# Rows of x fetched from pair 2 on, and two more units in the ring of expert weights

**Profiler page.** One profiled execution on the slowest core, in us unless ns is written; L12 is line 12 of the kernel. 1 busy time (PEld: TensorE's weight loads), 2 busy tenths in 40 slices (PEclk: granted clock), 3 DMA queues, 4 the chain that ended last, 5 costly groups with the idle time before them and its releaser, 6 DMA issues.

```text
span 759.3 us, 11754 instructions
## 1 busy us (share of the span) xinstructions
PE 735.1 (97%) x4992; PEld 563.4 (74%) x4992; DVE 412.4 (54%) x572; ACT 271.4 (36%) x371; POOL 164.0 (22%) x105
## 2 busy tenths in 40 slices
PE   8999999999999999999999999999999999999994
PEld 6998998999987644443489999989999875444441
DVE  5677556655475723353485745656554854243344
ACT  3564545534342111111256354455353320111112
POOL 2987693000020001000000349900001100100000
PEclk9999999999999999999999999999999999999998
DMA  8736674343389559999616366643436896599961
GB/s 332 293 125 197 206 243 169 112 142 136 124 375 346 209 222 386 421 421 421 261 60 261 141 193 243 213 149 112 162 116 263 315 379 247 215 415 416 423 263 57
DMA packets 30102, 185.70 MB, mean 245 GB/s; under 512 B 3992, under 2 KB 4576, under 8 KB 9440
## 3 DMA queue, kind: packets, MB, share of 16 engines
q1 hardware_dynamic: 24768, 173.03, 59.1%
q10 hardware_dynamic: 4128, 7.70, 3.0%
q0 software_dynamic: 1152, 4.19, 1.4%
HBM read 178.28 MB, written 3.15 MB: 239 GB/s over the span
## 4 chain that ended last, share of the span: by engine, by line
PE 82%; DVE 7%; POOL 5%; ACT 2%; DMA 2%; issue 1%; DVEq 0%; POOLq 0%; SPq 0%; ACTq 0%
PE ps L1832 15%; PE ps L1435 14%; PE ps L1437 13%; PE ps L1436 13%; PE ps L1875 8%; PE ps L1665 3%; PE ps L1800 2%; PE ps L1551 2%; PE ps L1890 2%; DVE w_lo L904 2%; PE ps L1891 2%; PE ps L1674 1%; POOL full_turns L809 1%; PE ps L1853 1%; POOL tables L810 1%
## 5 line engine op out<-in xcount | busy, mean ns | idle before, releaser
L904 DVE TENSOR_TENSOR w_lo<-raw,w_hi 128x2048 fp32r<-128x2048 f32 x68 | 155.8, 2297 | 75.2 <-ACT w_hi L500 74.8
L1435 PE MATMUL ps<-hT_hi,w_lo 128*128 128x256 f32 x640 | 184.3, 288 | 0.0
L1437 PE MATMUL ps<-hT_hi,w_hi 128*128 128x256 f32 x640 | 181.0, 283 | 0.0
L1436 PE MATMUL ps<-hT_lo,w_hi 128*128 128x256 f32 x640 | 180.9, 283 | 0.0
L500 ACT ACTIVATE w_hi<-raw 128x2048 fp32r<-128x2048 f32 x68 | 121.0, 1785 | 165.6 <-PE ps L1437 153.4
L1435 PEld LDWEIGHTS ps<-hT_hi,w_lo 128*128 128x128 f32 x640 | 122.0, 191 | 3.5 <-issue 3.1
L1436 PEld LDWEIGHTS ps<-hT_lo,w_hi 128*128 128x128 f32 x640 | 122.1, 191 | 0.2
L1437 PEld LDWEIGHTS ps<-hT_hi,w_hi 128*128 128x128 f32 x640 | 122.1, 191 | 0.0
L1832 PE MATMUL ps<-ring,xg 128*64 128x512 f32 x512 | 113.8, 594 | 2.3 <-issue 2.3
L1832 PEld LDWEIGHTS ps<-ring,xg 128*64 128x64 f32 x512 | 36.6, 137 | 73.2 <-issue 72.4
L1326 DVE TENSOR_TENSOR xt<-xt,ps 128x512 f32<-128x512 f32 x64 | 39.6, 681 | 82.8 <-PE ps L1891 82.8
(11 more groups left out here) (263 smaller groups left out, 1279.3 us busy)
## 6 DMA issues: line engine op xcount, KB each, us to landing
ring<-moe_weights SPq DMA_DIRECT2D x96, 1024.0 KB, 12.9
raw<-mix_weights SPq DMA_DIRECT2D x64, 1024.0 KB, 5.0
x_rows<-xt ACTq DMA_DIRECT2D x4, 512.0 KB
raw<-mix_weights SPq DMA_DIRECT2D x4, 384.0 KB, 4.5
cst<-constants ACTq DMA_DIRECT2D x1, 1099.0 KB, 5.6
xt<-x SPq DMA_DIRECT2D x2, 512.0 KB, 4.8
raw<-mix_weights SPq DMA_DIRECT2D x2, 512.0 KB, 14.3
out<-hn SPq DMA_DIRECT2D x2, 512.0 KB, 2.7
```

Of the source, the lines that this page charges most:

```text
L904: dve.tensor_tensor(lo[:, 0:width], raw[:, u % RAW_SLOTS, 0:width], hi[:, 0:width].bitcast(F32), ALU.subtract).then_inc(split_lo, 1)
L1435: pe.matmul(out_, lhs[1], rhs[0], start=start, stop=False, **kw)
L1436: pe.matmul(out_, lhs[0], rhs[1], start=False, stop=False, **kw)
L1437: return pe.matmul(out_, lhs[0], rhs[0], start=False, stop=stop, **kw)
```

**Starting point.**

| what | value |
|---|---|
| time, median of 3 | 764.49 us (762.63 to 765.18) |
| profiled execution, its own time | 761.1 us |
| its span | 759.3 us |
| TensorE busy | 735.1 us (97% of the span) |
| VectorE busy | 412.4 us (54%) |
| ScalarE busy | 271.4 us (36%) |
| GpSimd busy | 164.0 us (22%) |
| bytes moved by DMA | 185.70 MB, 245 GB/s over the span |
| chain that ended last | TensorE 82%, VectorE 7%, GpSimd 5% |

**Computes.**

```python
h = rmsnorm(x, g_ffn[l])
group = argmax(h @ w_group_router + b_group)          # 1 of 4 groups
top_logit, top_i = top_k(expert_logits_in_group, 2)   # 2 of its 4 experts
weights = p_group * softmax(top_logit)
hid = silu(h @ w_gate[e]) * (h @ w_up[e])             # for every expert e
x = x + sum_e combine[:, e] * (hid @ w_down[e])
```

**Patch.** Only the first group of four experts is still gathered by matmuls. Pairs 2 to 7 are fetched as rows, two pairs more than before. The second buffer of gathered tokens (`hh_at`) and the memory of `xhi` (`hn_at`) become places 15 and 16 of the ring; the load of unit 16 waits until the last gather has read `xhi`. `place_weights`, from which the row numbers come, moves between the two halves of pair 0's gate and up, and the fetches no longer wait for the second gather. The rows of pair 2 are turned between the halves of pair 0's down. `count_passes` on VectorE moves behind the row numbers. The filler matmul reads constants and has 384 columns in place of 512, since its old operand now lies in the ring. The branches for `BY_ROWS` and the DRAM tensor `y_rows` are deleted.

```diff
-RING = 15
-BY_ROWS = 0
-FETCHED = 4
+RING = 17
+FETCHED = 2
...
-    xg = [place("xg0", [P, CHUNKS, 4 * CAP], F32, hTf_at)[0], place("xg1", [P, CHUNKS, 4 * CAP], F32, hh_at)[0]]
+    xg, _ = place("xg", [P, CHUNKS, 4 * CAP], F32, hTf_at)
...
+    places += [hh_at, hn_at]
...
+                elif v == 16:
+                    sp.wait_ge(fill_full, layer * N_FILLS + FILL_INDEX["gather0_3"] + 1)
...
-                if FETCHED == 4:
-                    pool.wait_ge(fill_full, layer * N_FILLS + FILL_INDEX["gather1_3"] + 1)
+                pool.wait_ge(fill_full, layer * N_FILLS + FILL_INDEX["gather0_3"] + 1)
                 for q in range(FETCHED, PAIRS):
...
-                    count_passes()
                     bank_ = filled("weights")
...
                     dve.sem_inc(indices_ready, 1)
+                    count_passes()
...
             def keep_busy(n):
                 for _ in range(n):
-                    pe.matmul(ps[:, 4, :], m_hi[:, 0, 0:P], m_hi[:, 0:2, :].rearrange("p a b -> p (a b)"),
+                    pe.matmul(ps[:, 4, 0:3 * P], exact("ones"), exact_cst[:, :, :].rearrange("p a b -> p (a b)"),
                               start=True, stop=True)
...
                     for p in range(PAIRS):
-                        gate_up(p)
                         if p == 0:
+                            gate_up(p, (0,))
                             pe.wait_ge(tokw_ready, layer + 1)
                             pe.wait_ge(sel_ready, r * GROUPS + GROUPS)
                             place_weights()
+                            gate_up(p, (1,))
+                        else:
+                            gate_up(p)
...
-                        if FETCHED <= p + 1 < PAIRS:
+                        if FETCHED < p + 1 < PAIRS:
                             turn_rows(p + 1)
...
-                        if p >= 1:
+                        if p == 1:
+                            down(p - 1, (0,))
+                            turn_rows(p + 1)
+                            down(p - 1, (1,))
+                        elif p >= 1:
                             down(p - 1)
-                        if p < 2 < FETCHED:
-                            for b in range(2):
-                                gather(1, 2 * p + b)
```

More of the change, by code:

```diff
@@ L71 @@
 for _p in range(PAIRS):
-    FILLS += [f"scatter{_p - 2}_{i}" for i in range(4)] if _p >= BY_ROWS + 2 else []
+    FILLS += [f"scatter{_p - 2}_{i}" for i in range(4)] if _p >= 2 else []
     FILLS += [f"rows{_p + 1}_{_b}" for _b in range(2)] if FETCHED <= _p + 1 < PAIRS else []
-    FILLS += [f"gather1_{2 * _p + _b}" for _b in range(2)] if _p < 2 < FETCHED else []
 FILLS += [f"scatter{_p}_{i}" for _p in (PAIRS - 2, PAIRS - 1) for i in range(4)]
@@ L120 @@
                   ("group", 16),
-                  ("quarters", GROUPS + EXPERTS), ("ids", 2), ("base", 16), ("by_rows", 16)):
+                  ("quarters", GROUPS + EXPERTS), ("ids", 2)):
     CONST[_name] = (_at, _at + _n)
@@ L135, with build @@
 ACT_LAYER_STEPS = 2
-def build(nc, x, positions, mix_weights, moe_weights, params, g_final, constants, out, x_rows, y_rows):
+def build(nc, x, positions, mix_weights, moe_weights, params, g_final, constants, out, x_rows):
     import concourse.bass as bass
@@ L226, in build @@
     by_place = [place(f"rows{i}", [P, D_MODEL], F32, gates_at + i * 4096)[0] for i in range(2)]
-    back = [place(f"back{i}", [P, D_MODEL], F32, at)[0]
-            for i, at in enumerate((hn_at, hn_at + 4096, hTf_at, hTf_at + 4096))]
-    y_out = [place(f"y_out{i}", [P, D_MODEL], F32, gates_at + 8192 + i * 4096)[0] for i in range(2)]
     x_again, _ = place("x_again", [P, TILES, D_MODEL], F32, hh_at)
@@ L248, in build @@
     token_of, _ = place("token_of", [P, PAIRS], U32)
-    row_of, _ = place("row_of", [P, 2, TILES], U32)
     slot_of, _ = place("slot_of", [P, TILES, EXPERTS])
@@ L374, in build @@
         rows_landed = [sem(f"rows_landed{i}") for i in range(2)]
-        y_staged, y_stored = sem("y_staged"), [sem(f"y_stored{i}") for i in range(2)]
-        back_landed, back_added = [sem(f"back_landed{t}") for t in range(TILES)], sem("back_added")
         x_back = [sem(f"x_back{i}") for i in range(DEPTH)]
@@ L413, in extra_passes @@
             return total, mine
[L415 to L421, removed]
         def fill_bank(name):
@@ L522, in _ @@
             act.dma_start(x_rows[SEQ:SEQ + 1, :].rearrange("a (b n) -> (a b) n", b=4), zero_row).then_inc(rows_stored, 16)
-            act.dma_start(y_rows[BY_ROWS * P:BY_ROWS * P + 1, :].rearrange("a (b n) -> (a b) n", b=4), zero_row
-                          ).then_inc(rows_stored, 16)
             act.dma_start(pos_i[:, :], positions.broadcast_to([P, SEQ])).then_inc(pos_landed, 16)
@@ L600, in _ @@
                     act.activation(tables[:, :, :], tables[:, :, :], ACT.Sin).then_inc(tables_ready, 1)
-                act.wait_ge(rows_stored, 32)
+                act.wait_ge(rows_stored, 16)
                 copy("kr", kr[0:MLA_QK, :], pj("kr")[0:MLA_QK, 0:SEQ])
@@ L710, in turned @@
                         act.activation(hidT[:, :, :], HT, ACT.Copy).then_inc(hidT_ready, 1)
-                        if p >= BY_ROWS:
-                            act.wait_ge(selt_full, scatters(r, p) + 1)
-                            act.activation(selT[:, :, :], SELT, ACT.Copy).then_inc(selT_ready, 1)
+                        act.wait_ge(selt_full, r * PAIRS + p + 1)
+                        act.activation(selT[:, :, :], SELT, ACT.Copy).then_inc(selT_ready, 1)
                     def high_y(p):
-                        if 0 < BY_ROWS == p:
-                            act.wait_ge(y_stored[0], stores(r, 0))
                         act.wait_ge(y_half_full, r * PAIRS + p + 1)
@@ L721, in high_y @@
                         act.activation(y_hi[:, 512:1024], Y[:, 512:1024], ACT.Copy).then_inc(y_hi_ready, 1)
[L723 to L731, removed]
                     act.wait_ge(scomb_ready, r + 1)
@@ L737, in one_pass @@
                         turned(p - 1)
-                        (store_y if p - 1 < BY_ROWS else high_y)(p - 1)
+                        high_y(p - 1)
                     more = extra_passes(act, layer)
@@ L855, in _ @@
                 norm_rstd(layer * 2 + 1)
-                pool.wait_ge(rows_stored, 32 + 16 * TILES * (layer + 1))
-                pool.wait_ge(indices_ready, (1 + (BY_ROWS > 0)) * layer + 1)
-                if FETCHED == 4:
-                    pool.wait_ge(fill_full, layer * N_FILLS + FILL_INDEX["gather1_3"] + 1)
+                pool.wait_ge(rows_stored, 16 + 16 * TILES * (layer + 1))
+                pool.wait_ge(indices_ready, layer + 1)
+                pool.wait_ge(fill_full, layer * N_FILLS + FILL_INDEX["gather0_3"] + 1)
                 for q in range(FETCHED, PAIRS):
@@ L867, in _ @@
                                             ).then_inc(rows_landed[q % 2], 16)
[L868 to L878, removed]
                 norm_rstd(layer * 2 + 2)
@@ L1226, in token_weights @@
                     dve.tensor_tensor(tokw[:, :, :, 0], r1[:, :, :], r2[:, :, :], ALU.add).then_inc(tokw_ready, 1)
[L1228 to L1240, removed]
                 def ranked():
@@ L1285, in gathered @@
                         gain = param("g_ffn", layer)[:, 2 * b:2 * b + 2].unsqueeze(2).broadcast_to([P, 2, 4 * CAP])
-                        dve.tensor_tensor(xg[g % 2][:, 2 * b:2 * b + 2, :], bank_.rearrange("p (c s) -> p c s", c=2),
+                        dve.tensor_tensor(xg[:, 2 * b:2 * b + 2, :], bank_.rearrange("p (c s) -> p c s", c=2),
                                           gain, ALU.mult).then_inc(fills_taken, 1)
@@ L1292, in turned_rows @@
                             gain = param("g_ffn", layer)[:, 4 * b:4 * b + 4].unsqueeze(2).broadcast_to([P, 4, P])
-                            dve.tensor_tensor(xg[q // 2 % 2][:, 4 * b:4 * b + 4, q % 2 * P:(q % 2 + 1) * P],
+                            dve.tensor_tensor(xg[:, 4 * b:4 * b + 4, q % 2 * P:(q % 2 + 1) * P],
                                               bank_.rearrange("p (c s) -> p c s", c=4), gain,
                                               ALU.mult).then_inc(fills_taken, 1)
[L1297 to L1307, removed]
                     def hidden(p):
@@ L1320, in scattered @@
                         if p == 0:
-                            dve.wait_ge(rows_stored, 32 + 16 * TILES * (layer + 1))
+                            dve.wait_ge(rows_stored, 16 + 16 * TILES * (layer + 1))
                         for i in range(4):
@@ L1329, in low_y @@
                     def low_y(p):
-                        if 0 < BY_ROWS == p:
-                            dve.wait_ge(y_stored[1], stores(r, 1))
                         for n in range(2):
-                            dve.wait_ge(y_hi_ready, 2 * scatters(r, p) + n + 1)
+                            dve.wait_ge(y_hi_ready, 2 * (r * PAIRS + p) + n + 1)
                             cols = slice(n * 512, (n + 1) * 512)
@@ L1351, in one_pass @@
```

(51 more changed lines are left out.)

**Outcome.** Run time went down by 1.1%.

The changed kernel takes 756.43 us (median of 5, 754.51 to 758.21) against 764.49 us: 0.9889 of the time before, 95% interval 0.9857 to 0.9922. In a second set of runs it took 755.23 us against 761.98 us, 0.9897 (0.9863 to 0.9931). The profiled execution took 754.65 us, with a span of 752.8 us against 759.3 us.

A forecast was written before the change was run, and what follows sets the result against it. TensorE was taken to bound the experts' stage, with DMA the second limit. Gains of 1.9 us (gather exchange), 1.0 us (waits) and perhaps a few tenths (filler), about 3 us a layer, 6 us in all, gave 758.8 us, range 755.0 to 764.0.

The forecast's parts named there:

- TensorE sets the end, and the second gather costs more than the rows that replace it: Experts' stage: 4.18 us of gather matmuls leave TensorE's chain, 2.24 us of turned rows enter; 1.9 us a layer gained.
- The waits for the last weights vanish: 1.0 us a layer: Near the end of the experts' stage: TensorE's waits of 0.33 and 0.73 us vanish, 1.0 us a layer more.
- The two places give about 5 us of lead, and the extra rows cost the weights next to nothing: Weight loads: 2 MB earlier, about 5 us of lead, against about 1 MB of rows, 2.5 us, mostly in idle DMA time.
- The rows of pair 2, the first to be fetched, arrive in time: Experts' stage: asked for at about 267.5 us, landing in 8.4 to 12.2 us, needed at about 280 us.
- the shorter filler gives a few tenths: Filler matmul on TensorE: making it shorter may give a few tenths of a us a layer.
- the way to the other side: Clock: less filler idles TensorE; 4 us more work a layer at 1.2 GHz gives about 766.5 us; slower by over 0.3%: 0.07.
- its sum of 6 us: Whole kernel: the gains of both layers' experts' stages together, about 3 us a layer, 6 us in all.

**Why the prediction was right in its sum, and which of its terms missed.**

The main cause of the gain is a pair that works only together: TensorE's work in the experts' stage became 2 us a layer shorter, since the second gather (32 matmuls that collected the tokens of pairs 2 and 3) gave way to fetched rows, and two more places in the ring brought the last weights 5 us a layer forward, early enough for the shorter work to count. The experts' stages are 3.63 and 3.77 us shorter in the two layers, without their first gather, 7.4 us together, against 8.1 us between the times. With the two additional ring places alone (a kernel that leaves out what is done with the second gather's result) they are 1.44 and 1.55 us shorter. With the gather exchanged for rows alone, the ring put back to 15 places (761.02 us), they are 0.05 us longer and 1.09 us shorter. The forecast was 758.8 us in a range of 755.0 to 764.0 us; 756.43 us was measured.

**TensorE sets the end, and the second gather costs more than the rows that replace it.** Forecast: 4.18 us of gather against 2.24 us of turned rows, 1.9 us a layer. Measured: 2.09 us twice against 1.02 + 1.12 = 2.14 us, so 2.0 us; with the larger ring in place, the exchange shortened the stage by 2.2 us. The term holds, but only together with the larger ring: with 15 places it is worth 0 to 1.1 us a layer. There TensorE waited 3.10 us for weights instead of 1.06 us in layer 1, and the work taken off it became waiting.

**The waits for the last weights vanish: 1.0 us a layer.** They did, 1.06 us in layer 1 and 0.62 + 0.57 = 1.19 us in layer 2. The term was too small: the half of gate and up behind each wait takes 3.65 us and without the wait 3.43 us, 0.44 us a layer for the two. With 17 places and everything else at the old work, the stage lost 1.44 and 1.55 us, which is the waits and these restarts.

**The two places give about 5 us of lead, and the extra rows cost the weights next to nothing.** Both hold. Counted from the end of the first gather, the last weights land at 104.1 and 104.2 us in the kernel before and at 99.2 and 99.1 us with the two places alone. In the changed kernel, with the rows as well, they land at 97.0 to 99.8 us in six stages of three traces. The rows' own price is not measured by itself, since the exchange also frees ring places about 2 us sooner; the two together bring the weights forward by 0.9 us on average. The transfers of the additional rows start at 266.7 and 268.2 us, where the kernel before moved 139 GB/s up to 270 us and 195 GB/s behind it. The Trainium skill, "DMA: Bandwidth & Descriptors", section "Issuing engines are not separate DMA queues", says that transfers started by GpSimd and by SyncE run on the same 16 DMA engines and interleave; the traces agree: a fetch of 512 KB landed in 4.3 us at best in the changed kernel and in up to 12.2 us in the kernel before.

**The rows of pair 2, the first to be fetched, arrive in time.** Forecast: asked for at 267.5 us, needed at about 280 us, landing in 8.4 to 12.2 us. The trace has the first request at 266.7 us, its landing 6.8 us later at 273.5 us, and the rows turned at 278.97 us straight after the half of down; TensorE did not wait. The step holds, with 5 us to spare.

**The step that failed: the shorter filler gives a few tenths.** It gave nothing: from the start of the router's matmuls on TensorE to the first gather it is 10.48 us before and 10.46 us after, because VectorE's chain sets that stretch. With the narrow filler TensorE idles 1.49 us instead of 0.87 us before the ranking, and the first gather more often runs at 1.2 GHz for part of its length: 5.30 us on average in ten stages, against 4.43 us in four with the wide filler. The forecast named this as the way to the other side and put it at 4 us of work a layer; it is about 0.9 us, from few stages. A second estimate comes from the mean granted clock, which is lower with the narrow filler, 0.9902 against 0.9925 in the kernel before and 0.991 against 0.994 in the changed one: since time spent at half the clock lowers the mean by half its share and costs half its length, that is some 1.8 to 2.3 us of a kernel of 760 us. The changed kernel with a 512-column filler took 753.36 us.

**What stays open.** 7.4 us less in the stages, about 1.7 us more for the clock and 0.8 us more between the first layer's experts and the second layer's make about 4.9 us. Of the 0.8 us (248.6 to 248.9 us in four traces with rows from pair 2 on, 247.6 to 248.1 us in three with rows from pair 4 on), 0.5 us is one wait of TensorE for VectorE in the attention branches, in all of the four and in none of the three:

```profile
PE ps L1599 <- DVE probs L1039: 0.5, 1, 0.5
```

Why VectorE comes later there was not found. The times say 8.5 us (6.0 to 10.9) in the first set and 7.9 us (5.3 to 10.4) in the second, so some 3 us of the gain are not placed by the traces.

The same sum leaves about 4 us over with the ring put back to 15 places, with the ring alone and with the wide filler, and nothing in the kernel before with the narrow filler, each with an interval of 2 to 4 us on either side. So what is left over may go with something that all kernels built on the changed one share; the change also deletes, for example, a small transfer to `y_rows` at the start. No run takes this apart. It may also lie in the spread of the executions. The lowest execution of the changed kernel is 6.8 us below the lowest of the kernel before in the second set (753.47 against 760.30 us), close to the 6.5 us between the two traces. Executions also differ by about 5 us already before the experts begin: the first gather starts at 255 to 256 us in three traces and at 260 to 261 us in four, of kernels of either kind. The late ones lose some 3 us of it between 40 and 60 us, where GpSimd's position tables are done at 56.3 to 56.6 us in place of 53.2 to 53.7 us and TensorE is busy for 15.6 to 15.8 in place of 18.5 us. The timed executions have no traces that would tell how often each case came up.

So the forecast's nearness to the measured time owes something to luck: its sum of 6 us lacks 1.4 us of the stages' gain, the clock's loss, the 0.8 us between the stages and the 3 us that nothing places.

**What to carry to other kernels.**

When two resources are close together, here TensorE at 97% and a DMA at 421 GB/s through the middle of the stage, shortening the one can just move the wait to the other, as in layer 1 with the ring of 15: look for the "issue" pieces in the chain, and ask whether the transfer that ends them comes earlier too. Two more buffers paid here because the stage's front, at 139 GB/s, still had room for 2 MB. A filler that keeps TensorE busy through another engine's chain should not be made shorter because its time is "free": measure the clock of the work behind it.

**What the runs showed of the hardware.**

- With the narrower filler, which leaves TensorE idle for 1.49 in place of 0.87 us before a few small matmuls, what follows ran more often at the lower clock: 0.86 and 0.76 granted against 1.00 in the stretches shown, with pairs of gather matmuls at up to 0.63 us against 0.39 us. The first gather was slow in 9 of 10 stages against 1 of 4. No run changes the idle time without the filler's width.
- The DMA engines moved 421 GB/s for 40 us, in both kernels, with rows and weights both under way. The Trainium skill, "DMA: Bandwidth & Descriptors", section "Where 436 GB/s comes from", gives 435.2 GB/s as the fabric's rate; the trace stays 3% under it.
- A block of matmuls that starts behind a wait for weights takes longer than the same block in a stream: 3.65 us against 3.43 us for 16, in all four waits of the kernel before.
